# Dot products of a PEER layer that read the token rows from SBUF instead of PSUM, with one product buffer

## The diff under test

ScalarE copies the four PSUM banks of the replicated rows to the upper half of `xnT`, once, as soon as TensorE has written them. The dots read the rows there, and wait for the copies instead of for TensorE. The upper half was one of the two product buffers, so all products go to the lower half, and each dot waits for the dot before it instead of the one before that.

```diff
-        products = [xnT[:, i * UC:(i + 1) * UC, :].rearrange("p k t -> p (k t)") for i in range(2)]
+        product, x_rep = (xnT[:, i * UC:(i + 1) * UC, :].rearrange("p k t -> p (k t)") for i in range(2))
...
-        x_rep = flat[:, 0:D]
...
+                act.wait_ge(rep_done, 1)
+                for b in range(4):
+                    nc.scalar.activation(x_rep[:, b * BLOCK:(b + 1) * BLOCK], ps[:, b, :], ACT.Copy).then_inc(rep_copied, 1)
...
-                    if done >= 2:
-                        dve.wait_ge(dotted, done - 1)
+                    if done >= 1:
+                        dve.wait_ge(dotted, done)
                     wait_landed(dve, n)
                     u = ring[:, slot(n), :]
-                    nc.vector.scalar_tensor_tensor(out=products[k % 2], in0=u, scalar=1.0, in1=x_rep, op0=ALU.mult, op1=ALU.mult,
+                    nc.vector.scalar_tensor_tensor(out=product, in0=u, scalar=1.0, in1=x_rep, op0=ALU.mult, op1=ALU.mult,
                                                    accum_out=dots[:, g, k:k + 1]).then_inc(dotted, 1)
...
-                dve.wait_ge(rep_done, 1)
+                dve.wait_ge(rep_copied, 4)
                 dot(0, 0)
```

More of the change, by code:

```diff
@@ L199, in hybrid_layer @@
             sem("o_ready"), sem("ml_ready"), sem("ml_turned"), sem("mix_ready"))
-        x1_ready, squared, sum_done, root_done, xn2_ready, xn2_turned, xn2T_ready, rep_done = (
+        x1_ready, squared, sum_done, root_done, xn2_ready, xn2_turned, xn2T_ready, rep_done, rep_copied = (
             sem("x1_ready"), sem("squared"), sem("sum_done"), sem("root_done"),
-            sem("xn2_ready"), sem("xn2_turned"), sem("xn2T_ready"), sem("rep_done"))
+            sem("xn2_ready"), sem("xn2_turned"), sem("xn2T_ready"), sem("rep_done"), sem("rep_copied"))
         s_done, s_copied, soft_in, soft_out, idx_ready, acts_ready, v_idx_ready, spread_ready = (
```

## The program it belongs to

```python
# xn2 = RMSNorm(x + mix); q = xn2 @ w_query; idx, gate = top 16 of the product keys, per token and head
def block(args):
    xb, ib, gb = args
    u = jnp.take(expert_u, ib, axis=0)
    act = jax.nn.gelu(jnp.einsum('td,thkd->thk', xb, u), approximate=False)
    vv = jnp.take(expert_v, ib, axis=0)
    return jnp.einsum('thk,thkd->td', gb * act, vv)
```

## Where the time went without the edit

| | before |
|---|---|
| time, median of 3 runs | 465.34 us (464.66 to 465.39) |
| profiled execution, slowest core: span | 464.4 us |
| cores: span | 461.6 to 464.4 us |
| TensorE busy | 283.6 us (61%) |
| VectorE busy | 156.9 us (34%) |
| ScalarE busy | 57.7 us (12%) |
| GpSimd busy | 68.2 us (15%) |
| moved by DMA | 152.13 MB, mean 328 GB/s |
| the 32 dots (L925) | 71.3 us, 2283 ns each, first at 295.0 us, last at 403.4 us |

### Profiler output for the unedited kernel

One profiled execution on the slowest core, in us unless ns is written; L12 is line 12 of the kernel. 1 busy time (PEld: TensorE's weight loads), 2 busy tenths in 40 slices (PEclk: granted clock), 3 DMA queues, 4 the chain that ended last, 5 costly groups with the idle time before them and its releaser, 6 DMA issues.

```text
span 464.4 us, 4873 instructions; the slowest of 8 cores (461.6 to 464.4 us)
## 1 busy us (share of the span) xinstructions
PE 283.6 (61%) x1740; PEld 118.9 (26%) x1740; DVE 156.9 (34%) x339; ACT 57.7 (12%) x98; POOL 68.2 (15%) x76
## 2 busy tenths in 40 slices
PE   0499879656956566557547657324305476698674
PEld 0396344111822122101013225123102122132011
DVE  0323111000401000000020074779999899940001
ACT  3421210000001000200000003006022150001000
POOL 2100000000000000000000012334413243457100
PEclk9999899999975655565657567557655597979657
DMA  7999999999999999999999999999999999999991
GB/s 215 334 339 346 337 339 346 343 308 338 344 345 341 350 347 316 334 339 346 344 344 342 344 310 339 339 341 335 349 343 343 320 342 329 337 339 341 335 316 64
DMA packets 22639, 152.13 MB, mean 328 GB/s; under 512 B 3768, under 2 KB 4024, under 8 KB 4156
## 3 DMA queue, kind: packets, MB, share of 16 engines
q1 hardware_dynamic: 13104, 94.51, 60.2%
q0 software_dynamic: 9216, 56.86, 36.2%
q10 hardware_dynamic: 296, 0.45, 0.4%
HBM read 161.80 MB, written 0.26 MB: 349 GB/s over the span
## 4 chain that ended last, share of the span: by engine, by line
SPq 34%; DMA 23%; issue 14%; DVE 13%; PE 12%; ACT 1%; DVEq 1%; POOL 0%; POOLq 0%; ACTq 0%
SPq L261 34%; DMA ring<-weights 15%; DMA ring<-expert_v,v_idx 6%; DVE xnT L925 5%; PE ps L362 3%; DVE x_nat L933 3%; DMA x_nat<-x_window 2%; PE ps L327 2%; PE ps L577 2%; PE ps L352 1%; PE ps L479 1%; PE ps L525 1%; ACT x_nat L601 0%; PE ps L342 0%; PE ps L369 0%
## 5 line engine op out<-in xcount | busy, mean ns | idle before, releaser
L327 PE MATMUL ps<-ring,xnT 128*32 128x256 f32 (+1 forms) x512 | 67.3, 552 | 32.2 <-DMA ring<-weights 32.2
L925 DVE SCALAR_TENSOR_TENSOR xnT<-ring,ps 128x2048 f32<-128x2048 f32 x32 | 71.3, 2283 | 0.2 <-DVE x_nat L916 0.2
L299 POOL DMA_INDIRECT ring<-expert_u,idx x32 | 30.2, 943 | 208.7 <-DVE idx L885 151.7
L577 PE MATMUL ps<-ring,x_nat 128*32 128x512 f32 x256 | 40.8, 750 | 16.1 <-DMA ring<-expert_v,v_idx 15.1
L327 PEld LDWEIGHTS ps<-ring,xnT 128*32 128x32 f32 (+1 forms) x512 | 23.9, 139 | 75.3 <-issue 72.6
L455 PE MATMUL ps<-ring,mixT 128*32 128x512 f32 x128 | 29.1, 996 | 19.5 <-DMA ring<-weights 17.9
L308 POOL DMA_INDIRECT ring<-expert_v,v_idx x32 | 32.4, 1013 | 35.8 <-DVE xnT L925 22.7
L327 PE MATMUL ps<-ring,work 128*32 128x256 f32 x256 | 24.0, 521 | 15.0 <-DMA ring<-weights 15.0
L533 PE MATMUL ps<-work,rows 128*128 128x512 f32 x8 | 6.6, 1004 | 23.4 <-DVE x_nat L969 23.4
L577 PEld LDWEIGHTS ps<-ring,x_nat 128*32 128x32 f32 x256 | 7.6, 119 | 47.8 <-issue 47.7
L479 PE MATMUL ps<-ident_twice,x_nat 128*128 128x128 f32 x64 | 11.4, 356 | 11.4 <-DVE idx L885 11.4
(11 more groups left out here) (249 smaller groups left out, 284.9 us busy)
## 6 DMA issues: line engine op xcount, KB each, us to landing
ring<-weights SPq DMA_DIRECT2D x88, 1024.0 KB, 33.5
x_nat<-x_window SPq DMA_DIRECT2D x2, 1024.0 KB, 9.8
ring<-expert_u,idx POOLq DMA_INDIRECT x32, 18.8
ring<-expert_v,v_idx POOLq DMA_INDIRECT x32, 17.7
smalls<-small ACTq DMA_DIRECT2D x1, 297.5 KB, 8.4
out<-work SPq DMA_DIRECT2D x1, 128.0 KB, 1.7
out<-work ACTq DMA_DIRECT2D x1, 128.0 KB, 1.8
sxT<-gains ACTq DMA_DIRECT2D x1, 18.0 KB
```

What stands on the lines that cost most here:

```text
L299: pool.indirect_dma_start(ring[:, slot(n), :], None, expert_u, bass.IndirectOffsetOnAxis(ap=idx[:, g, k:k + 1], axis=0))\
L327: last = nc.tensor.matmul(ps[g * rows_of:(g + 1) * rows_of, bank, 0:width], lhs(k, g), w[:, kk * 1024 + g * width:kk * 1024 + (g + 1) * wi ...
L577: last = nc.tensor.matmul(ps[b * OWN:(b + 1) * OWN, 4, :], spread[:, g, k, :], v[:, b * BLOCK:(b + 1) * BLOCK], start=False, stop=g == 1 a ...
L925: nc.vector.scalar_tensor_tensor(out=products[k % 2], in0=u, scalar=1.0, in1=x_rep, op0=ALU.mult, op1=ALU.mult, accum_out=dots[:, g, k:k + ...
```

## Expected

DMA transfers were taken as the bound. Copies (2.8 us) lay off the path, SBUF input gave nothing, and 4.3 us of later dots fitted inside 17.7 us of backlog: 0 us, 465.3 us, range 464.3 to 469.5.

## Measured

Change in run time: +1.1%.

The kernel became slower: 471.26 us (median of 4 runs, 470.02 to 471.87) against 465.37 us for the kernel before beside it; the ratio is 1.0113, with a 95% interval of 1.0087 to 1.0138. The profiled execution took 471.87 us by its own time, and the span of its slowest core is 470.2 us (cores: 465.5 to 470.2 us).

A forecast was written before the change was run, and what follows sets the result against it.

The forecast's parts named there:

- The sum: Whole kernel: no bytes added, copies off the path, later dots covered by queued transfers; 0 us change, chance of same 0.64.
- the 17.7 us of backlog: DMA queue during the dots: median from expert_v gather issue to landing, taken to cover 4.3 us of VectorE delay.
- The size of the wait: VectorE dots, single product buffer: 24 of 32 dots each start 0.18 us later, 4.3 us more.
- The dots gain nothing from SBUF: VectorE dots: input place gives nothing, 128x512 takes 0.69 us with both inputs in SBUF or one in PSUM.
- The ScalarE copies cost nothing: ScalarE before the query product: four copies at about 0.69 us, 2.8 us in all, nothing on the path.
- The way to slower that was named: Dots beside gathers: SBUF contention costs VectorE 26 us, plus 4.3, less 17.7: 13 us, 478 us; slower overall 0.26.
- A full DMA row: Profile's DMA share: engines busy nine tenths or more in all slices but first and last, so shorter dots hardly matter.

## Review

### Why the prediction was wrong

**The sum was 0 us and the time 465.3 us; measured were 5.9 us more (465.37 to 471.26 us).** The main cause is the wait of each dot for the dot directly before it, which the single product buffer needs. It ends VectorE's dots more than 6 us later (24 pauses that make 6.2 us), the second list of expert_v indices comes as much later, and the DMA queues have run low by then: on all eight cores the DMA share between 406 and 426 us fell from 0.97 to 1.01 before to 0.73 to 0.85 after. Shown from both sides: with two product buffers again and the rows still in SBUF the kernel took 466.64 us against 466.39 us for the kernel before (ratio 1.0004, 0.9985 to 1.0023); with the rows back in PSUM and the single buffer kept it took 472.22 us (ratio 1.0135, 1.0104 to 1.0165). The late list alone is enough for 4.4 us, as the test below shows. But in the changed kernel the shortage begins earlier, while dots still free slots: on core 3 the share is 0.65 from 406 to 410 us, and the last dot starts at 412.2 us. How the 5.9 us divide between slots that come free late and the late list was not measured.

**The step that failed: the delay "is well inside the 17.7 us of backlog".** The 17.7 us were the median from issue to landing over all 32 gathers of expert_v. That is neither the queue's slack nor its value at the moment that counts. In the kernel before, the median by time of issue is 17.9 us for gathers issued from 374 to 390 us, 16.3 us from 390 to 398 us, 14.3 us from 398 to 406 us, and 12.7 us from 406 to 412 us. With the queues running dry, a gather still took 6.1 us from issue to landing (in the kernel with the rows back in PSUM and the single buffer kept, issued from 406 to 412 us), and that part is no slack. And between the last gather of the first list (406.56 us) and the first of the second (410.99 us) nothing can be issued, so the queue drains on. The test: three instructions of 6.0 us in all, whose results nobody reads, put into the kernel before behind the last dot, so that the dots free the slots as before and the second list comes 6.1 us later, took it to 470.84 us against 465.98 us (ratio 1.0095, 1.0068 to 1.0123), and the DMA share fell to 0.10 between 414 and 418 us. They make TensorE's sums late too, which free slots for the second list, but from 406 us on GpSimd waited 9.3 us for the list and 0.5 us for sums (3.4 and 0.8 us in the kernel before). With the same three instructions ahead of the second dot instead, the kernel took 470.95 us. The real slack was about 1 to 2 us: these 6.1 us cost 4.4 us, and the wait at 13 of the 24 places alone, which made the dots 3.7 us longer, cost 2.6 us (ratio 1.0055, 1.0035 to 1.0076).

**The size of the wait: 4.3 us forecast, 6.2 us measured.** It was taken as 0.18 us for each of 24 dots from the small instructions that wait for one another, which start 0.11 us behind the end of the one before. The dots started about 0.18 us behind it: 2.47 us from start to start instead of 2.21 us, 0.26 us each. The count of 24 places was right. The read of the accumulator that ends a dot doesn't explain the longer gap, for it ends about 0.01 us after the product, and a dot behind an instruction without such a read shows the gap as well (below, the kernel with the three instructions ahead of the second dot). What differs is the number of waits in the program: one before the small instructions, two before a dot (for the dot before and for its tile). The second dot follows a small instruction in the kernel before and in the changed kernel. In the kernel before it has two waits, with the single product buffer three, and the third, for the first dot, has long been met. The lines, in the timeline's columns: the dot behind the three added instructions, the second dot of the kernel before, and the second dot of the changed kernel.

```profile
318.91 2.29 DVE L925 SCALAR_TENSOR_TENSOR xnT<-ring,ps 128x2048 f32<-128x2048 f32 x1 [0.17 <-DVE xnT L1040]
```

```profile
311.90 2.29 DVE L925 SCALAR_TENSOR_TENSOR xnT<-ring,ps 128x2048 f32<-128x2048 f32 x1 [0.17 <-DVE x_nat L916]
```

```profile
314.33 2.29 DVE L928 SCALAR_TENSOR_TENSOR xnT<-ring,xnT 128x2048 f32<-128x2048 f32 x1 [0.24 <-DVE x_nat L919]
```

The gap before the second dot is 0.24 us on all eight cores in the changed kernel, and also with the rows back in PSUM, and 0.17 us on all eight in the kernel before, and also in the changed kernel with two product buffers. So a third wait costs 0.07 us there. That the second is what makes 0.17 us out of 0.11 us fits this, but no run tested it. The Trainium skill, "VectorE: DVE Perf Modes", section "The DRAIN you can't avoid", has eight copies that take the same time with a semaphore behind each as with one behind the last. The dots of this case, which write alternate buffers, don't behave so: the wait costs 0.26 us on top of 2.21 us. The same section says that an instruction that is not held starts earlier, and the trace agrees: without the wait a dot starts 2.21 us after one that lasts 2.28 us. Had they behaved like those copies, the change would have been free on VectorE; the measurement decides.

**The dots gain nothing from SBUF: right.** 2293 ns for a dot with both inputs in SBUF, 2283 ns with the rows in PSUM.

**The ScalarE copies cost nothing: right.** Forecast 2.8 us off the path, measured 2.07 us, followed by 15.7 us of waiting. The changed kernel with two product buffers has them too and shows no loss.

**The way to slower that was named was the wrong one.** Contention of two-input dots with the gathers was priced at 1.01 us of VectorE for each of 26 gathers, 478 us in all. The contention is there, but it is GpSimd that waits: gathers last 2.20 us instead of 0.99 us, and are back at 0.99 us with the rows back in PSUM, while the dots keep their length. The Trainium skill, "SBUF — State Buffer", section "SBUF: two separate sides", says that a VectorE instruction with two SBUF inputs contends with a GpSimd instruction that reads SBUF. The trace agrees on that, with the 2.20 us against 0.99 us. A gather has the time of a whole dot to go out, so nothing is lost: the kernel with two product buffers and the rows in SBUF shows gathers of 1.91 us at no cost. And in the kernel before, a lag of one whole dot on the gathers that wait for a dot, all but the last, left it at 466.41 us against 466.39 us. How a gather and a dot divide the access to SBUF was not measured.

**A full DMA row was read as slack.** Nines in every slice but the first and the last say that the DMA engines are the bound, and that held. They don't say how near the feeding of the queue is to failing. The loss is DMA time all the same: not more bytes, but engines that stood still while slots and the list were late. The profile's chain that ended last (the work that led to the last instruction, followed back; start us, us, what) did give a warning in the kernel before. It follows VectorE through the last dots and the small instructions behind them, and only then turns to TensorE:

```profile
403.43 2.30 DVE xnT L925 x3
...
410.80 0.70 DVE mixT L962
411.64 4.48 PE ps L525 x8
```

The prediction took the slack from the DMA row and the landing times alone.

### What to carry to other kernels

Where transfers are the bound, ask at each point where their issue has to stop (here: all slots taken, the next list of indices not yet made) when the queue then runs dry, from the latency of the transfers issued just before that point, less the latency of a transfer on a nearly empty queue. Here that gives an estimate of about 3 us from the traces: in the kernel before, the last gather of the first list goes out at 406.56 us and lands 13.6 us later, at 420.2 us; the next would have to go out 6.1 us earlier, at 414.1 us, and goes out at 410.99 us. That is more than the 1 to 2 us by which the delays were free, but near them, and far from 17.7 us. A median over the kernel hides it, and a chain that ends just at that point is on the critical path, although no row of the busy shares says so; read the chain that ended last beside them. A second output buffer that nobody reads can still earn its place: it lets an instruction begin before the one ahead of it has ended.

### What the runs showed of the hardware

- A dot (2048 columns, with an accumulator) that waits for the dot before it starts 2.47 us after it, one that doesn't 2.21 us; the product lasts 2.28 to 2.29 us either way.
- An indirect gather issued beside a dot with both inputs in SBUF kept GpSimd busy for 2.20 us (dots with pauses) or 1.91 us (dots without), against 0.99 us beside a dot with one input in PSUM. The dots grew by no more than 0.01 us: 2293 ns against 2283 ns.
- VectorE started an instruction that waits for the one before it 0.11 us behind its end where the program has one wait, 0.17 us with two and 0.24 us with three. Only the third was taken away and put back alone.
- Writing the product to PSUM instead of SBUF changed the dot by less than 0.02 us (2296 against 2287 ns), and its accumulator read took 0.14 us instead of 0.08 us.
